# Attention with paired score tiles and one denominator matmul per pair, in a two-layer mixer kernel

### What is the reference?

```python
h = rmsnorm(x, g_norm) * (1.0 + scale[:, None]) + shift[:, None]   # scale, shift from silu(c) @ w_mod
u = h @ w_in                                                       # q, kv latents, gates, pool, conv
...
s = (jnp.einsum('bqhd,bkhd->bhqk', qn, k_nope)
     + jnp.einsum('bqhr,bkr->bhqk', qr, k_rope)).astype(jnp.float32) * ATTN_SCALE
p = jax.nn.softmax(s, axis=-1).astype(v.dtype)
return jnp.einsum('bhqk,bkhd->bqhd', p, v)
...
y = x + gate[:, None] * (mixed @ w_out)
```

### What does the change do?

Scores of two key tiles go to two neighbouring banks, and one exp reads both (128 x 1024). VectorE adds the two tiles of exps, and the matmul with ones runs once per pair on that sum, one pair later. The denominators have one bank instead of two, background tiles a fixed bank of their own (general tiles rotate over five). Rope's three first operations read PSUM on VectorE, and ScalarE's copy is gone. In layer 0 the squares, statistics and x times rstd are placed ahead of the first four modulation tiles in program order.

```diff
+        ps2 = sb("ps2", (128, 3, 512), BF)
...
-        psG = [stack.enter_context(nc.psum_tensor("psG%d" % i, [128, 512], F32)) for i in range(4)]
+        psS = [stack.enter_context(nc.psum_tensor("psS%d" % i, [128, 1024], F32)) for i in range(2)]
+        psB = stack.enter_context(nc.psum_tensor("psB", [128, 512], F32))
+        psG = [psS[0][:, 0:512], psS[0][:, 512:1024], psS[1][:, 0:512], psS[1][:, 512:1024], psB[:, :]]
+        BG_BANK = 4
         psO = [stack.enter_context(nc.psum_tensor("psO%d" % i, [128, 512], F32)) for i in range(2)]
-        psD = [stack.enter_context(nc.psum_tensor("psD%d" % i, [128, 512], F32)) for i in range(2)]
-
-        st = {"g": 0, "s": 0, "ring": 0, "ring_order": [0, 1, 2]}
+        psD = stack.enter_context(nc.psum_tensor("psD", [128, 512], F32))
+
+        st = {"g": 0, "ring": 0, "ring_order": [0, 1, 2]}
         def bank_general():
-            i = st["g"] % 4
+            i = st["g"] % 5
             st["g"] += 1
-            return i
-
-        def bank_scores():
-            i = st["s"] % 3
-            st["s"] += 1
             return i
...
         def rope(ps_ap, ps_key, half, out_ap, out_key):
-            S.add("act", lambda e: e.activation(out=ropeA[:, :], in_=ps_ap[0:64, :], func=AF.Copy),
-                  reads=[ps_key], writes=["ropeA"])
-            S.add("dve", lambda e: e.tensor_copy(out=ropeS[0:32, :], in_=ropeA[32:64, :]),
-                  reads=["ropeA"], writes=["ropeS"])
-            S.add("dve", lambda e: e.tensor_copy(out=ropeS[32:64, :], in_=ropeA[0:32, :]),
-                  reads=["ropeA"], writes=["ropeS"])
+            S.add("dve", lambda e: e.tensor_tensor(out=ropeA[:, :], in0=ps_ap[0:64, :], in1=cs[:, 0, hsl(half)],
+                                                   op=ALU.mult),
+                  reads=[ps_key, "c_cs"], writes=["ropeA"])
+            S.add("dve", lambda e: e.tensor_copy(out=ropeS[0:32, :], in_=ps_ap[32:64, :]),
+                  reads=[ps_key], writes=["ropeS"])
+            S.add("dve", lambda e: e.tensor_copy(out=ropeS[32:64, :], in_=ps_ap[0:32, :]),
+                  reads=[ps_key], writes=["ropeS"])
             S.add("dve", lambda e: e.tensor_tensor(out=ropeS[:, :], in0=ropeS[:, :], in1=cs[:, 1, hsl(half)],
                                                    op=ALU.mult),
                   reads=["ropeS", "c_cs"], writes=["ropeS"])
-            S.add("dve", lambda e: e.tensor_tensor(out=ropeA[:, :], in0=ropeA[:, :], in1=cs[:, 0, hsl(half)],
-                                                   op=ALU.mult),
-                  reads=["ropeA", "c_cs"], writes=["ropeA"])
             S.add("dve", lambda e: e.tensor_tensor(out=out_ap, in0=ropeA[:, :], in1=ropeS[:, :], op=ALU.add),
                   reads=["ropeA", "ropeS"], writes=[out_key])
 
-        for j in range(4):
-            mod_part(0, j)
...
+        def xnorm_stats(l):
             for half in range(2):
                 for c in range(8):
...
+
+        def xnorm_apply(l):
             for half in range(2):
...
+        def layer(l):
...
+            if l > 0:
+                xnorm_stats(l)
+            xnorm_apply(l)
@@ -675,46 +678,56 @@
                 hh = h % 2
                 u = h * 2 + qh
                 ob = u % 2
-                banks = {}
-
-                def Sop(kt):
-                    a = bank_scores()
-                    banks[kt] = a
-                    pk = "psG%d" % a
+
+                def Spair(jp):
+                    for t in range(2):
+                        kt = 2 * jp + t
+                        a = 2 * (jp % 2) + t
+                        pk = "psG%d" % a
+                        S.add("pe", lambda e, kt=kt, a=a: e.matmul(
+                            psG[a][:, :], knT[hh][:, kt * 128:(kt + 1) * 128], qnT[hh][:, hsl(qh)], start=True,
+                            stop=False),
+                            reads=["knT%d_%d" % (hh, kt // 4), "qnT%d_%d" % (hh, qh)], writes=[pk])
+                        S.add("pe", lambda e, kt=kt, a=a: e.matmul(
+                            psG[a][:, :], krall[l][0:68, kt * 128:(kt + 1) * 128], qrT[hh][0:68, hsl(qh)],
+                            start=False, stop=True),
+                            reads=["krall_ctx%d" % l if kt < 4 else "krall_cur%d_%d" % (l, (kt - 4) // 4),
+                                   "krm%d" % l, "qrT%d_%d" % (hh, qh), "qrm%d" % hh], writes=[pk])
+
+                def Epair(jp):
+                    p = jp % 2
+                    S.add("act", lambda e: e.activation(
+                        out=pT[:, p * 1024:(p + 1) * 1024], in_=psS[p][:, :], func=AF.Exp, scale=ATTN_SCALE),
+                        reads=["psG%d" % (2 * p), "psG%d" % (2 * p + 1)], writes=[pkey(2 * p), pkey(2 * p + 1)])
+
+                def Vpair(jp):
+                    for t in range(2):
+                        kt = 2 * jp + t
+                        slot = 2 * (jp % 2) + t
+                        S.add("pe", lambda e, kt=kt, slot=slot: e.matmul(
+                            psO[ob][:, :], vtok[:, kt * 512 + h * 128:kt * 512 + (h + 1) * 128],
+                            pT[:, slot * 512:(slot + 1) * 512], start=(kt == 0), stop=(kt == 11)),
+                            reads=[vkey(kt), pkey(slot)], writes=["psO%d" % ob])
+
+                def PSop(jp):
+                    s0 = 2 * (jp % 2)
+                    S.add("dve", lambda e: e.tensor_tensor(
+                        out=ps2[:, jp % 3, :], in0=pT[:, s0 * 512:(s0 + 1) * 512],
+                        in1=pT[:, (s0 + 1) * 512:(s0 + 2) * 512], op=ALU.add),
+                        reads=[pkey(s0), pkey(s0 + 1)], writes=["ps2_%d" % (jp % 3)])
+
+                def Dop(jp):
                     S.add("pe", lambda e: e.matmul(
-                        psG[a][:, :], knT[hh][:, kt * 128:(kt + 1) * 128], qnT[hh][:, hsl(qh)], start=True,
-                        stop=False),
-                        reads=["knT%d_%d" % (hh, kt // 4), "qnT%d_%d" % (hh, qh)], writes=[pk])
-                    S.add("pe", lambda e: e.matmul(
-                        psG[a][:, :], krall[l][0:68, kt * 128:(kt + 1) * 128], qrT[hh][0:68, hsl(qh)], start=False,
-                        stop=True),
-                        reads=["krall_ctx%d" % l if kt < 4 else "krall_cur%d_%d" % (l, (kt - 4) // 4), "krm%d" % l,
-                               "qrT%d_%d" % (hh, qh), "qrm%d" % hh], writes=[pk])
-
-                def Eop(kt):
-                    a = banks[kt]
-                    slot = kt % 4
-                    S.add("act", lambda e: e.activation(
-                        out=pT[:, slot * 512:(slot + 1) * 512], in_=psG[a][:, :], func=AF.Exp, scale=ATTN_SCALE),
-                        reads=["psG%d" % a], writes=[pkey(slot)])
-
-                def Vop(kt):
-                    slot = kt % 4
-                    S.add("pe", lambda e: e.matmul(
-                        psO[ob][:, :], vtok[:, kt * 512 + h * 128:kt * 512 + (h + 1) * 128],
-                        pT[:, slot * 512:(slot + 1) * 512], start=(kt == 0), stop=(kt == 11)),
-                        reads=[vkey(kt), pkey(slot)], writes=["psO%d" % ob])
-                    S.add("pe", lambda e: e.matmul(
-                        psD[ob][:, :], ones[:, :], pT[:, slot * 512:(slot + 1) * 512], start=(kt == 0),
-                        stop=(kt == 11)),
-                        reads=["ones", pkey(slot)], writes=["psD%d" % ob])
+                        psD[:, :], ones[:, :], ps2[:, jp % 3, :], start=(jp == 0), stop=(jp == 5)),
+                        reads=["ones", "ps2_%d" % (jp % 3)], writes=["psD"])
 
                 def finalize():
+                    Dop(5)
                     rd = r3(2)[:, ob * 512:(ob + 1) * 512]
                     at = r3(0)[:, ob * 512:(ob + 1) * 512]
                     rk = "R3_2_%d" % ob
-                    S.add("act", lambda e: e.activation(out=rd, in_=psD[ob][:, :], func=AF.Ln),
-                          reads=["psD%d" % ob], writes=[rk])
+                    S.add("act", lambda e: e.activation(out=rd, in_=psD[:, :], func=AF.Ln),
+                          reads=["psD"], writes=[rk])
                     S.add("act", lambda e: e.activation(out=rd, in_=rd, func=AF.Exp, scale=-1.0),
                           reads=[rk], writes=[rk])
                     S.add("dve", lambda e: e.tensor_tensor(out=at, in0=psO[ob][:, :], in1=rd, op=ALU.mult),
@@ -723,20 +736,23 @@
                                                            op=ALU.mult),
                           reads=["R3_0_%d" % ob, "mix%d_%d" % (h, qh)], writes=["mix%d_%d" % (h, qh)])
 
-                Sop(0)
-                Sop(1)
-                for kt in range(12):
-                    Eop(kt)
-                    if kt == 1 and pending["fin"] is not None:
+                Spair(0)
+                Spair(1)
+                for jp in range(6):
+                    Epair(jp)
+                    PSop(jp)
+                    if jp == 0 and pending["fin"] is not None:
                         pending["fin"]()
```

(32 more changed lines are left out.)

### What did one profiled run look like?

One profiled execution on the slowest core, in us unless ns is written; L12 is line 12 of the kernel. 1 busy time (PEld: TensorE's weight loads), 2 busy tenths in 40 slices (PEclk: granted clock), 3 DMA queues, 4 the chain that ended last, 5 costly groups with the idle time before them and its releaser, 6 DMA issues.

```text
span 630.6 us, 7741 instructions; the slowest of 8 cores (625.2 to 630.6 us)
## 1 busy us (share of the span) xinstructions
PE 494.5 (78%) x2582; PEld 218.6 (35%) x2628; DVE 254.3 (40%) x397; ACT 259.7 (41%) x443; POOL 43.3 (7%) x61
## 2 busy tenths in 40 slices
PE   0015699996778888899598699999588888899982
PEld 0011245543323333344242144644233333334430
DVE  1013642268742333330143634257772333330446
ACT  1204533152135555566123834143135656566213
POOL 1024000002000000002001000002000000010000
PEclk9999999999789999999798599999789999999996
DMA  7999846356200444447948025325000000062008
GB/s 170 231 171 157 127 53 80 35 122 65 36 1 6 67 74 74 68 73 97 164 71 117 9 26 90 53 54 101 0 1 1 1 1 1 2 88 46 1 1 267
DMA packets 41398, 44.18 MB, mean 70 GB/s; under 512 B 7360, under 2 KB 37440, under 8 KB 41168
## 3 DMA queue, kind: packets, MB, share of 16 engines
q0 software_dynamic: 35792, 32.09, 37.2%
q1 hardware_dynamic: 5568, 11.59, 5.9%
HBM read 68.95 MB, written 6.82 MB: 120 GB/s over the span
## 4 chain that ended last, share of the span: by engine, by line
PE 67%; DMA 10%; DVE 8%; ACT 8%; issue 5%; DVEq 0%; ACTq 0%; POOL 0%; POOLq 0%
PE psG L503 19%; PE psG L790 9%; DMA ring<-w_mod 7%; PE psO L703 7%; PE psD L707 6%; PE psG L688 6%; PE psG L684 6%; PE psG L324 3%; ACT hT L697 3%; DMA ring<-w_out 3%; PE psG L491 2%; PE psG L645 2%; PE psG L657 2%; PE psG L632 2%; PE psG L600 1%
## 5 line engine op out<-in xcount | busy, mean ns | idle before, releaser
L503 PE MATMUL psG<-hT,ring 128*128 128x512 bf16 (+1 forms) x625 | 146.5, 389 | 15.5 <-ACT hT L447 6.2
L697 ACT ACTIVATE hT<-psG 128x512 bf16<-128x512 f32 x192 | 106.3, 595 | 46.6 <-PE psG L688 46.6
L503 PEld LDWEIGHTS psG<-hT,ring 128*128 128x128 bf16 (+1 forms) x640 | 63.1, 100 | 98.3 <-issue 29.5
L703 PE MATMUL psO<-hT 128*128 128x512 bf16 x180 | 68.3, 380 | 23.6 <-ACT hT L697 23.6
L688 PE MATMUL psG<-qrT,krall 68*128 68x512 bf16 x192 | 73.3, 382 | 0.4
L707 PE MATMUL psD<-hT,ones 128*128 128x512 bf16 x191 | 72.5, 379 | 1.2 <-ACT hT L697 0.5
L684 PE MATMUL psG<-qnT,knT 128*128 128x512 bf16 x184 | 70.0, 381 | 1.4 <-DVE mixT L617 1.0
L790 PE MATMUL psG<-mixT,ring 128*128 128x512 bf16 x251 | 56.7, 386 | 5.0 <-DMA ring<-w_out 4.7
L299 PE MATMUL psG<-scb,ring 128*128 128x1 bf16 x384 | 11.5, 164 | 48.5 <-DMA ring<-w_mod 48.5
L703 PEld LDWEIGHTS psO<-hT 128*128 128x128 bf16 x192 | 18.7, 98 | 63.4 <-issue 47.8
L720 DVE TENSOR_TENSOR R<-psO,R 128x512 f32<-128x512 f32 x16 | 11.1, 692 | 72.3 <-ACT R L718 72.3
(11 more groups left out here) (86 smaller groups left out, 513.8 us busy)
## 6 DMA issues: line engine op xcount, KB each, us to landing
ring<-w_mod POOLq DMA_DIRECT2D x12, 1024.0 KB, 10.7
ring<-w_in POOLq DMA_DIRECT2D x8, 1024.0 KB, 12.2
xT_s<-xT SPq DMA_DIRECT2D x8, 512.0 KB, 14.6
ring<-w_out POOLq DMA_DIRECT2D x4, 1024.0 KB, 16.0
yT<-xT_s SPq DMA_DIRECT2D x16, 256.0 KB, 3.2
ckvT_out<-ckvT SPq DMA_DIRECT2D x4, 512.0 KB, 2.8
ring<-w_in POOLq DMA_DIRECT2D x2, 896.0 KB, 13.7
ring<-w_uq POOLq DMA_DIRECT2D x2, 576.0 KB, 6.7
```

What stands on the lines that cost most here:

```text
L503: S.add("pe", lambda e, a=a, k=k, s=s, off=off, w=w, cw=cw, half=half: e.matmul(psG[a][0:cw, :], ring[s][:, k * w + off:k * w + off + cw], ...
L697: S.add("act", lambda e: e.activation(out=pT[:, slot * 512:(slot + 1) * 512], in_=psG[a][:, :], func=AF.Exp, scale=ATTN_SCALE), reads=["ps ...
L703: S.add("pe", lambda e: e.matmul(psO[ob][:, :], vtok[:, kt * 512 + h * 128:kt * 512 + (h + 1) * 128], pT[:, slot * 512:(slot + 1) * 512], ...
```

### What were the times without the change?

| what | us |
|---|---|
| median of three runs | 632.38 |
| profiled execution, its own time | 632.27 |
| span of its slowest core (core 6) | 630.6 |
| TensorE busy in the span (78%) | 494.5 |
| ScalarE busy (41%) | 259.7 |
| VectorE busy (40%) | 254.3 |
| TensorE busy of the 112.0 us from 471 to 583 (layer 1's attention) | 99.33 |

### Faster or slower?

The kernel now needs 4.5% more time.

The kernel after takes 662.19 us (median) against 632.59 us before; the ratio is 1.0453, with a 95% interval of 1.0436 to 1.0471. It is slower by 29.6 us, where 593 us was forecast. The ratio leaves out the executions in which the cores of a die ran at a lower clock (the longest 703.43 us), while the medians count them. The profiled span is 657.3 us (core 5), against 630.6 us.

A forecast was written before the change was run, and what follows sets the result against it. TensorE was taken to set attention's pace, with a bubble waiting for exps. Gains of 15 (layer 1), 12 (layer 0), 10 (start) and 2 us (rope) sum to 39, so 593 us, 8 in 10 between 581 and 607.

The forecast's parts named there:

- the new DVE additions lie off the path, since each sum is used one pair later: Attention units: VectorE's added pair sums were to cost no time, each being used one pair later.
- 0.7 us of the wait for exps goes away: Attention units: six wide exps for twelve, fewer hand-overs and earlier PE work take 0.7 us off the 1.9 us bubble.
- the 1.3 us of matmuls: Attention units: six of twelve denominator matmuls vanish, each holding the chain for 0.22 us, saving 1.3 us a unit.
- The start: Before the input projection: the norm hides under weight loads, the first w_in load, around 58, becomes the limit; 10 us gained.
- The end of layer 0: Layer 0 attention: the last two units' savings vanish in the wait for w_out; six units count, 12 us.
- The 2 us for rope without ScalarE's copy: Stage before attention: rope without the ScalarE copy was to gain 2 us.
- The way to the other side: Start and attention: weight loads 10 us later, bank waits matching the removed matmuls; near 636 us (within 2% 0.05, slower 0.02).
- the price of 636 us: Whole kernel: the time expected if late weight loads and bank waits cancelled the gain.

### Why was the prediction wrong?

**The main cause.** The change put an addition on VectorE between each pair of exps and two things that TensorE needs: the denominator matmul, and the buffer that the exps of a later pair are written to. VectorE takes its operations in program order, and in 12 of the 16 units one addition stands behind the five operations of a rope, 3.8 us. TensorE then waits for the sum, 0.89 us in six of these units and 2.36 us in the other six (19.5 us in all), and in layer 1 another 0.65 to 0.79 us for the next exp. After that its matmuls start every 0.43 us instead of every 0.22 for some 3 to 6 us: its granted clock, 1.00 in the units of layer 1 with a rope before, averages 0.87 in them, that is, a quarter of the time at 1.2 instead of 2.4 GHz. Over layer 0's attention it averages 0.86 and over layer 1's 0.88 (0.97 and 1.00 before). With four buffers for pairs of exps instead of two, and denominator matmuls three pairs after their exps, TensorE waits for no sum, and the kernel took 621.76 us instead of 662.19. Putting only the exps and additions one pair earlier in their queues, with the same work and buffers, took it to 600.97 us; this also removes the wait of the second step below.

**A unit's account.** Of the units with a rope, in layer 1, one took 14.92 us before and 18.62 us after. TensorE's waits rose from 1.7 to 4.5 us (+2.8), the six missing matmuls saved 1.3 us, and the clock cost about 2.4 us (an estimate from its average: 26% of 18.62 us at half speed is 4.84 us for 2.42 us of work). The sum, +3.9, is close to the +3.7 measured. Twelve such units would make 44 us of the 45.3 us that attention lost. With the earlier places a unit took 13.34 us: waits of 1.5 us, clock at 1.00, so the 1.58 us gained on the kernel before are nearly the six matmuls alone.

**The step that failed: "the new DVE additions lie off the path, since each sum is used one pair later".** One pair is about 1.5 us at TensorE's pace (one pair's exp follows the last after 1.52 us in the units at the end, which have no rope). The prediction compared this slack with nothing: it did not ask what else stands in VectorE's queue, and by its load VectorE looks idle (busy 40% of the span before, 46% after). Rope was in the trace of the kernel before, 3.1 us long on VectorE, and harmless there: in five units TensorE waited for nothing but exps. The change made it 3.8 us long and put the additions behind it. They also held the exp buffers, of which there were two pairs, so the hold-up reached ScalarE as well (4.28 us idle for one exp). Without the additions, and with all twelve denominator matmuls back, the kernel took 636.03 us.

**The second step that failed: 0.7 us of the wait for exps goes away.** In the kernel after this wait was longer than before, 2.5 us a unit instead of 1.7. The second exp of a unit stood behind Ln and Exp of the unit before and behind the query copy on ScalarE, and TensorE stopped 1.76 us for it (8.8 us in five units). Even units without a rope gained next to nothing: from exp to the same exp in the next unit 11.00 us, against 11.12 before. So there the 1.3 us of matmuls came back as this wait. Where the exps were put in earlier, the 1.76 us fell to 0.24 us a unit, and rope units to 13.34 us, 12.30 with four buffers as well.

**What the clock did.** The prediction priced every wait at its own length. With rope put back to ScalarE's copy, TensorE waited just as long in total (22.7 us in five units, against 22.6), the clock was granted at 0.98 instead of 0.87, and the kernel took 642.15 us, about 20 us less. What differs in the rows is how close the waits lie: 1.74 and 0.80 us with twelve matmuls between them, where the kernel after has 2.36 and 0.65 us with one matmul between them, or 0.88, 0.89 and 0.79 us with four and one. That it is their closeness which lowers the clock is read from this pair of kernels, and not tested by itself. The page "TensorE: Matmul & The Clock Gate" of the Trainium skill (A second HAM failure mode: psum-queue depth-cycling) tells of a kernel whose short idles between groups of matmuls let the clock swing between its two levels; the traces here agree, with matmuls of 0.38 and 0.63 us of the same shape in one unit.

**What was right, and what was luck.** The start: norm statistics ahead of the modulation matmuls were forecast at 10 us; with only the old order put back the kernel took 671.47 us, so they are worth 10.7 us, and the first input weights, which TensorE then waits for until 57.82 us, are the new limit, as forecast (58). The end of layer 0 did remain a wait for w_out, 17.32 us after its issue. The 2 us for rope without ScalarE's copy, in the stages before attention, are luck: these stages did gain 3.2 and 3.0 us, but with the copy put back they took 112.0 and 160.6 us, no more than the 112.1 and 160.8 without it. What did shorten them was not tested; the general tiles' rotation over five banks instead of four is one candidate.

**The way to the other side.** The prediction had named it, in part: banks that make TensorE wait for ScalarE and VectorE, and weight loads pushed back by 10 us at the start. The loads were not pushed back: the last of the first four modulation tiles ran at 49.82 us, against 49.98 before. The banks' share is small: with the same banks, but four pair buffers and the earlier places, the one wait left in a rope unit is for the background bank, held by rope's reads, 0.5 us a unit (2.6 us in five units), and the kernel took 594.13 us. The additions' place in the queue, and the clock, were not in it, and the price of 636 us was too low.

### What carries over to other kernels?

Before work moves to an engine that looks idle, list what else its queue holds in program order around that place, and compare the longest run of it with the slack that buffers and consumers leave. Where the run is longer (here 3.8 us against 1.5), issue the urgent operation earlier or widen the slack; the move itself can be right. A wait of TensorE should be priced with the slow matmuls that may follow it: here they cost about as much as the added wait (2.4 and 2.8 us a unit), while waits of 1.7 us a unit in the kernel before cost no clock.

### What did the runs show of the hardware?

- A copy of 32 x 512 f32 on VectorE took 0.415 us from SBUF and 0.68 us from PSUM. The page "VectorE: DVE Perf Modes" of the Trainium skill (Why PSUM operands drop a tier) says that f32 from PSUM has no faster mode, as PSUM has a single read port for VectorE; the two durations agree with that.
- One exp over two banks (128 x 1024) took 1.023 us, two of 128 x 512 took 0.595 us each: 0.17 us saved a pair. ScalarE was busy 37% of the span of the kernel after, so its time was not the limit; its order was.
- Equal sums of TensorE's waits (22.6 and 22.7 us in five units) came with granted clocks of 0.87 and 0.98: the sum of the waits did not tell what the clock would be. In the kernel after the clock was 1.00 from 505.16 to 509.60 us, where TensorE ran nine matmuls and then waited, and 0.50 from 510.8 to 516.6 us, where it ran without a gap.
